# Low half of the down weights: an accumulating DMA onto the negated high half in place of VectorE's subtraction

## The chip, the cores and the metric

The kernel runs on 1 core of one Trainium2 chip. The metric is the device time of one execution in microseconds (us); lower is better.

## What is computed

Two layers over 512 latent tokens of width 1024, all in float32. Every layer is a macaron: a gated feed-forward, a token mixer, a second gated feed-forward, each after an RMS norm with shift and scale, each added to the stream `h` through a gate. Layer 0 mixes by a grouped two-dimensional Fourier transform, layer 1 by a convolution module. Cut to what matters:

```python
D_MODEL, SEQ, DEPTH, D_FF = 1024, 512, 2, 2816
def swiglu(h, w_in, w_out):
    g, u = jnp.split(h @ w_in, 2, axis=-1)
    return (jax.nn.silu(g) * u) @ w_out
for i in range(DEPTH):
    m = split(silu(c) @ w_mod[i] + b_mod[i], 9)
    h = h + 0.5 * m[2] * swiglu(modulate(rms_norm(h), m[0], m[1]), w_ff_in[i, 0], w_ff_out[i, 0])
    h = h + m[5] * mixer_i(modulate(rms_norm(h), m[3], m[4]))
    h = h + 0.5 * m[8] * swiglu(modulate(rms_norm(h), m[6], m[7]), w_ff_in[i, 1], w_ff_out[i, 1])
```

The change concerns `w_out`, the "down" weights, 2816 x 1024 in each of four feed-forwards.

## The kernel before

**Precision by halves.** A product of float32 operands is made from three matmuls in the reduced type `fp32r`: each operand is split into a high half (the value rounded to `fp32r`) and a low half (the value less its high half), and TensorE adds high x high, low x high and high x low into one PSUM bank (`product`, lines 1545 to 1547, for the down weights; `in_chunk`, lines 1670 to 1677, for the up weights). For weights, ScalarE writes the high half (`w_hi`) and VectorE subtracts it from the raw tile to make the low half (`w_lo`).

**Tiling.** The feed-forwards are called FFA and FFB (layer 0), FFC and FFD (layer 1). Each is cut into NI = 11 slices of 256 hidden columns. Slice `i` needs two "up" units (two chunks of gate and up weights, 128 x 2048 each) and one "down" unit (128 x 2048, that is 1 MB). Step `i` of a feed-forward on TensorE is: up chunk 0 of slice `i`, up chunk 1 of slice `i`, in some steps a small sum for the modulation (`mod_sum`, lines 1553 and 1555), then the down products of slice `i-1` over eight output chunks. Steps run from 1 to 10; the down products of slice 10 are a last round of half-width matmuls (128x256), after which the next stage begins.

**Order of the work.** Everything is in raw Bass: each engine has its own instruction list in program order and waits on counting semaphores. Three pairs of buffers `w_hi[b]`, `w_lo[b]` rotate; `raw_pair` has two slots for up weights, `raw_down` is one buffer for down weights, and `raw_mod` holds two halves of modulation weights. In a step:

- SyncE's queue (`ff_step`, `ff_down` line 425, `mod_loads` line 437, pairs at lines 405 and 406) issues, in this order: the two halves of an up pair, once VectorE has made the low half that frees the slot; the load of the next down unit, once `s_w` says that the low half of the one before it is made; and in steps with a modulation unit two 1 MB loads of `w_mod`. A wait there holds all that is queued behind it.
- ScalarE (`ff_step`, line 653 for `down_hi`): the high half of down unit `i-1`, SiLU and high half of the product of chunk 0 (lines 788, 792), the next up unit's high half (line 800), `mod_hi` (line 660), the same for chunk 1. In the last step, 10, `down_hi` of unit 10 stands in the place of the first next up unit, ahead of `mod_hi` and of chunk 1.
- VectorE (`ff_step`): `down_lo` (line 1008), eight operations that accumulate the modulation (`mod_mac`, lines 1020 and 1025), product and its low half for chunk 0 (1208, 1212), the next up unit's low half (992), `mod_lo` (1031), chunk 1, `mod_row` (1048), eight updates of `h` from the PSUM banks (1218; half-width in the last round, 1225), another low half of an up unit.
- GpSimd is idle in the feed-forwards; it adds squares for the norms between them (lines 588, 593) and taps in the convolution.

TensorE waits on `s_w[b]` for a unit's low half, on `s_p` for the product, and in `down` from output chunk 4 on for the update of `h` that frees the bank (`s_h`). With a modulation unit it waits, ahead of the down products, for `mod_lo`. Step 1 of FFA is special: TensorE also transposes modulation rows (line 1563) between its up chunks, and VectorE runs `gate_columns` right after `down_lo`.

Of the kernel before, what the change touches and what calls it, by code (L numbers as in the profile page):

```python
# [29 lines left out]
F32 = mybir.dt.float32  # L30
F32R = mybir.dt.float32r
ALU = mybir.AluOpType
ACT = mybir.ActivationFunctionType
# [6 lines left out]
def hybrid_backbone(nc, x, c, w_mod, b_mod, w_ff_in, w_ff_out, fnet_w_out, fnet_b_out, conv_w_in,  # L40
# [7 lines left out]
    NI = FF // (2 * P)  # L48
# [51 lines left out]
    UP, DOWN, DOWN_LAST, FIRST = {}, {}, {}, {}  # L100
# [70 lines left out]
    with ctx:  # L171
# [3 lines left out]
        def sem(name):  # L175
            return ctx.enter_context(nc.semaphore(name))
# [6 lines left out]
        w_hi = [sb(f"w_hi{b}", [P, 16, P], F32R) for b in range(3)]  # L183
# [123 lines left out]

        s_w_hi = [sem(f"w_hi_ready{b}") for b in range(3)]
        s_w = [sem(f"w_ready{b}") for b in range(3)]

        s_mod_mac = sem("mod_accumulated")
        s_head_sum = sem("head_summed")
# [259 lines left out]
        def _(pool):  # L572
# [10 lines left out]
            def square_add(n, hf, o):  # L583
# [6 lines left out]
                else:  # L590
# [2 lines left out]
                    pool.tensor_tensor(sq_sum[:, hs], sq_sum[:, hs], tmp_a[:, o % 2, hs],  # L593
                                       ALU.add).then_inc(s_half_add[hf], 1)

            def ff_square_adds(n):
                for hf in range(2):
                    for o in range(1, KD - 1):
                        square_add(n, hf, o)

            def project_square_adds(n):
                for o in range(1, KD - 2):
                    for hf in range(2):
                        square_add(n, hf, o)
                for hf in range(2):
                    square_add(n, hf, KD - 2)

            ff_square_adds(1)
            project_square_adds(2)
            ff_square_adds(3)  # L610
            ff_square_adds(4)
            adds = 0
            for ch in range(KD):
# [24 lines left out]
            pool.wait_ge(s_merge, KD + 1)  # L638
            pair_lo(WO_UNITS[CONV][0], PAIR[CONV] + 4, 0)
            project_square_adds(6)  # L640


        @block.scalar
        def _(act):
# [6 lines left out]
            def down_hi(b, loads):  # L651
                act.wait_ge(s_down_in, loads)
                act.activation(w_hi[b][:], raw_down[:], ACT.Copy).then_inc(s_w_hi[b], 1)  # L653

            def mod_hi(unit, sum_before=False):
                act.wait_ge(s_mod_mac, unit * 8 + 8)
# [330 lines left out]
        def _(dve):  # L987
# [14 lines left out]
                if part == 1:  # L1002
                    ins.then_inc(s_w[b], 1)

            def down_lo(unit):
                b, use = unit
                dve.wait_ge(s_w_hi[b], use + 1)
                dve.tensor_tensor(w_lo[b][:], raw_down[:], w_hi[b][:].bitcast(F32),  # L1008
                                  ALU.subtract).then_inc(s_w[b], 1)

            def mod_mac(unit, half_ready, rows):

                for k in range(KD):
# [217 lines left out]

            def ff_step(f, i, par, unit, last_step, next_unit, after_down):

                down_lo((DOWN[f][0], i + (DOWN[f][1] - 1)))
                if after_down is not None:
                    after_down()
                if unit is not None:
                    mod_mac(unit, mod_half_ready(i * 16 + 16 * (FF_UNIT0[f] - HEAD + 2)), ring_rows)
                if unit is not None and after_down is not None:
                    mod_lo(unit)  # L1240
                gated(f, i, 0, par)
                if last_step:
                    down_lo(DOWN_LAST[f])
                else:
                    next_lo(f, i, 0, par)
                if unit is not None and after_down is None:
                    mod_lo(unit)
                gated(f, i, 1, par)
                if unit is not None:
                    mod_row(unit)  # L1250
                for d in range(KD):
                    flush(f, i - 1, d)
                if not last_step:
                    next_lo(f, i, 1, par)
                elif next_unit is not None:
                    pair_lo(next_unit[0], next_unit[1], 0)
# [796 lines left out]
```

## Time and profile before

| | |
|---|---|
| Time, median of 3 runs | 1851.21 us (1850.47 to 1852.03) |
| Profiled execution, first to last instruction (its span) | 1854.0 us; the page shows no time of its own besides |
| TensorE matmul busy | 1803.4 us (97%) |
| VectorE busy | 1198.1 us (65%) |
| ScalarE busy | 619.6 us (33%) |
| GpSimd busy | 171.7 us (9%) |
| DMA engines' mean busy share | 36.5% for the loads' queue, 128 GB/s over the span |
| TensorE's granted clock, mean | 0.989 of full |

Engine names in the rows: PE is TensorE's matmul, PEld its weight load, DVE is VectorE, ACT ScalarE, POOL GpSimd, SPq SyncE's queue of DMA issues. A row of a timeline gives start, duration, engine, line and operation, and in brackets how long the engine had been idle and who ended that. A row of groups gives count, busy time, mean of one in ns, and the idle time just before. Matmul durations overlap, since matmuls are pipelined: in the steady state one starts every 0.23 us.

### The profile page before, as it was taken

How to read it: one execution, taken by the hardware profiler on the slowest of the kernel's cores; microseconds unless marked ns; L12 is line 12 of the kernel's file. 1: busy time of each engine (PE TensorE's matmuls, PEld its weight loads, DVE VectorE, ACT ScalarE, POOL GpSimd, SP SyncE). 2: the span in 40 equal slices, each digit the busy share in tenths (PEclk: the TensorE clock that was granted, in tenths of full speed). 3: DMA queues.
4: the chain of work that ended last, by engine and by line, in shares of the span. 5: the costliest groups of instructions: out<-in, count | busy, mean ns of one | idle time of the engine just before them, and what ended most of it. 6: DMA issues, size and time to landing. Idle time of an engine off the chain costs nothing.

```text
span 1854.0 us, 22066 instructions
## 1 busy us (share of the span) xinstructions
PE 1803.4 (97%) x8604; PEld 1486.5 (80%) x8604; DVE 1198.1 (65%) x1541; ACT 619.6 (33%) x796; POOL 171.7 (9%) x148
## 2 busy tenths in 40 slices
PE   5899999998999999999999999999999999999999
PEld 2688888888898888888988888889764898888888
DVE  5876767667867676666676766547798555444454
ACT  2522222234342223222432222225776542222221
POOL 0000000002110000000200000002995200000000
PEclk8999999998999999999999999999999999999999
DMA  7753634431436354363154353411120321313201
GB/s 279 273 201 114 212 127 155 185 113 47 136 114 227 114 176 164 122 218 114 69 196 145 140 200 113 136 68 46 46 91 25 116 88 69 136 68 113 90 23 69
DMA packets 160395, 238.10 MB, mean 128 GB/s; under 512 B 3805, under 2 KB 110509, under 8 KB 160204
## 3 DMA queue, kind: packets, MB, share of 16 engines
q1 hardware_dynamic: 160016, 236.99, 36.5%
q8 instruction: 43, 0.70, 0.2%
q10 hardware_dynamic: 316, 0.23, 0.0%
q14 instruction: 20, 0.16, 0.0%
HBM read 235.11 MB, written 2.10 MB: 128 GB/s over the span
## 4 chain that ended last, share of the span: by engine, by line
PE 84%; DVE 6%; POOL 4%; ACT 3%; DMA 1%; issue 1%; SPq 0%; POOLq 0%; DVEq 0%; ACTq 0%
PE bank L1670 15%; PE bank L1672 15%; PE bank L1677 15%; PE bank L1545 10%; PE bank L1547 10%; PE bank L1546 10%; POOL tmp_c L628 3%; DVE mod_acc L1025 2%; PE bank L1927 1%; DVE w_lo L992 1%; PE bank L1617 1%; PE bank L1615 1%; PE bank L1619 1%; DMA raw_pair<-in_w_mod 1%; POOL sq_sum L593 1%
## 5 line engine op out<-in xcount | busy, mean ns | idle before, releaser
L1670 PE MATMUL bank<-a_hi,w_hi 128*128 128x512 f32 x1408 | 551.9, 392 | 6.2 <-ACT a_hi L686 4.7
L1672 PE MATMUL bank<-a_hi,w_lo 128*128 128x512 f32 x1408 | 548.9, 390 | 0.0
L1677 PE MATMUL bank<-a_lo,w_hi 128*128 128x512 f32 x1408 | 434.5, 390 | 1.3 <-DVE a_lo L1100 1.2
L1670 PEld LDWEIGHTS bank<-a_hi,w_hi 128*128 128x128 f32 x1408 | 265.0, 188 | 63.4 <-issue 6.3
L1218 DVE SCALAR_TENSOR_TENSOR h<-bank,half_gate,h 128x512 f32<-128x512 f32 x320 | 233.3, 745 | 121.7 <-PE bank L1547 121.1
L1677 PEld LDWEIGHTS bank<-a_lo,w_hi 128*128 128x128 f32 x1408 | 264.6, 188 | 57.3 <-DVE a_lo L1100 2.3
L1672 PEld LDWEIGHTS bank<-a_hi,w_lo 128*128 128x128 f32 x1408 | 264.9, 188 | 56.2 <-issue 1.4
L1545 PE MATMUL bank<-p_hi,w_hi 128*128 128x512 f32 (+1 forms) x768 | 289.5, 377 | 1.5 <-DVE h L1225 0.9
L1547 PE MATMUL bank<-p_lo,w_hi 128*128 128x512 f32 (+1 forms) x768 | 287.5, 374 | 0.0
L1546 PE MATMUL bank<-p_hi,w_lo 128*128 128x512 f32 (+1 forms) x768 | 287.4, 374 | 0.0
L992 DVE TENSOR_TENSOR w_lo<-raw_pair,w_hi 128x2048 fp32r<-128x2048 f32 x102 | 235.4, 2308 | 51.8 <-ACT w_hi L800 47.9
L788 ACT ACTIVATE tmp_a<-bank 128x512 f32<-128x512 f32 x88 | 52.6, 598 | 606.4 <-PE bank L1677 595.7
L1208 DVE TENSOR_TENSOR tmp_b<-tmp_a,bank 128x512 f32<-128x512 f32 x88 | 60.5, 687 | 281.0 <-ACT tmp_a L788 281.0
L653 ACT ACTIVATE w_hi<-raw_down 128x2048 fp32r<-128x2048 f32 x44 | 84.4, 1918 | 273.8 <-PE bank L1547 269.9
L1025 DVE SCALAR_TENSOR_TENSOR mod_acc<-raw_mod,silu_c,mod_acc 128x512 f32<-128x512 f32 x224 | 170.1, 760 | 8.6
L1545 PEld LDWEIGHTS bank<-p_hi,w_hi 128*128 128x128 f32 x768 | 146.8, 191 | 31.0 <-DVE h L1225 2.6
L1546 PEld LDWEIGHTS bank<-p_hi,w_lo 128*128 128x128 f32 x768 | 146.9, 191 | 25.4
L1547 PEld LDWEIGHTS bank<-p_lo,w_hi 128*128 128x128 f32 x768 | 146.8, 191 | 25.5
L800 ACT ACTIVATE w_hi<-raw_pair 128x2048 fp32r<-128x2048 f32 x80 | 152.1, 1902 | 0.0
L588 POOL TENSOR_TENSOR sq_sum<-tmp_a 128x256 f32<-128x256 f32 x10 | 7.9, 798 | 1241.0 <-ACT tmp_a L705 1241.0
L1008 DVE TENSOR_TENSOR w_lo<-raw_down,w_hi 128x2048 fp32r<-128x2048 f32 x44 | 100.6, 2286 | 8.8 <-ACT w_hi L653 8.7
L1212 DVE TENSOR_TENSOR p_lo<-tmp_b,p_hi 128x512 fp32r<-128x512 f32 x88 | 60.9, 692 | 58.7 <-ACT p_hi L792 58.7
(197 smaller groups left out, 1849.2 us busy)
## 6 DMA issues: line engine op xcount, KB each, us to landing
raw_pair<-in_w_ff_in SPq DMA_DIRECT2D x88, 1024.0 KB, 7.0
raw_mod<-in_w_mod SPq DMA_DIRECT2D x66, 1024.0 KB, 8.4
raw_down<-in_w_ff_out SPq DMA_DIRECT2D x44, 1024.0 KB, 8.6
raw_pair<-in_conv_w_in SPq DMA_DIRECT2D x8, 1024.0 KB, 6.8
raw_pair<-in_w_mod SPq DMA_DIRECT2D x6, 1024.0 KB, 16.0
raw_pair<-in_fnet_w_out SPq DMA_DIRECT2D x4, 1024.0 KB, 6.1
raw_pair<-in_conv_w_out SPq DMA_DIRECT2D x4, 1024.0 KB, 6.7
raw_mod<-in_x SPq DMA_DIRECT2D x4, 512.0 KB, 5.6
```

What stands on the lines that cost most here:

```text
L653: act.activation(w_hi[b][:], raw_down[:], ACT.Copy).then_inc(s_w_hi[b], 1)
L800: act.activation(w_hi[b][:], raw_pair[pair % 2][:, :, ch, :], ACT.Copy).then_inc(s_w_hi[b], 1)
L992: dve.tensor_tensor(w_lo[b][:], raw_pair[pair % 2][:, :, j, :], w_hi[b][:].bitcast(F32), ALU.subtract).then_inc(s_w[b], 1)
L1008: dve.tensor_tensor(w_lo[b][:], raw_down[:], w_hi[b][:].bitcast(F32), ALU.subtract).then_inc(s_w[b], 1)
L1025: dve.scalar_tensor_tensor(out=mod_acc[:], in0=rows(k), scalar=silu_c[:, k:k + 1], in1=mod_acc[:], op0=ALU.mult, op1=ALU.add).then_inc(s_m ...
L1218: dve.scalar_tensor_tensor(out=h[:, d], in0=ps[4 + d % 4][:], scalar=half_gate[:, f, d:d + 1], in1=h[:, d], op0=ALU.mult, op1=ALU.add).the ...
L1545: pe.matmul(bank, wh, xh, start=start, stop=False, skip_group_check=True)
L1546: pe.matmul(bank, wl, xh, start=False, stop=False, skip_group_check=True)
L1547: return pe.matmul(bank, wh, xl, start=False, stop=stop, skip_group_check=True)
L1670: pe.matmul(ps[banks + s][:], tile_hi, a_hi[:, k], start=k == 0, stop=False, skip_group_check=True)
L1672: pe.matmul(ps[banks + s][:], tile_lo, a_hi[:, k], start=False, stop=False, skip_group_check=True)
L1677: ins = pe.matmul(ps[banks + s][:], w_hi[b][:, s * KD + k], a_lo[:, k], start=False, stop=k == KD - 1, skip_group_check=True)
```

## The change

ScalarE writes the negated high half into `w_lo` right after the high half; GpSimd then issues a DMA from `raw_down` onto `w_lo` with `accum_op=add`, waits for it to land, and only then raises `s_w`. VectorE's `down_lo` is gone.

```diff
+        s_minus = sem("minus_hi_ready")
+        s_low = sem("low_half_accumulated")
...
+            def down_low(f):
+
+                for i in range(NI):
+                    b, use = DOWN_LAST[f] if i == NI - 1 else (DOWN[f][0], DOWN[f][1] + i)
+                    n = NI * f + i
+                    pool.wait_ge(s_w_hi[b], use + 1)
+                    pool.wait_ge(s_minus, n + 1)
+                    pool.dma_start(w_lo[b][:].bitcast(F32).rearrange("p a n -> p (a n)"),
+                                   raw_down[:].rearrange("p a n -> p (a n)"), accum_op=ALU.add).then_inc(s_low, 16)
+                    pool.wait_ge(s_low, 16 * (n + 1))
+                    pool.sem_inc(s_w[b], 1)
...
+            down_low(0)
             ff_square_adds(1)
             project_square_adds(2)
+            down_low(1)
             ff_square_adds(3)
+            down_low(2)
             ff_square_adds(4)
...
             project_square_adds(6)
+            down_low(3)
...
             def down_hi(b, loads):
                 act.wait_ge(s_down_in, loads)
                 act.activation(w_hi[b][:], raw_down[:], ACT.Copy).then_inc(s_w_hi[b], 1)
+                act.activation(w_lo[b][:], raw_down[:], ACT.Copy, scale=-1.0).then_inc(s_minus, 1)
...
-            def down_lo(unit):
-                b, use = unit
-                dve.wait_ge(s_w_hi[b], use + 1)
-                dve.tensor_tensor(w_lo[b][:], raw_down[:], w_hi[b][:].bitcast(F32),
-                                  ALU.subtract).then_inc(s_w[b], 1)
...
             def ff_step(f, i, par, unit, last_step, next_unit, after_down):
 
-                down_lo((DOWN[f][0], i + (DOWN[f][1] - 1)))
...
-                if last_step:
-                    down_lo(DOWN_LAST[f])
-                else:
+                if not last_step:
                     next_lo(f, i, 0, par)
```

The order of the instructions on ScalarE in the last step of FFA, before:

```order
L653 ACTIVATE w_hi<-raw_down 128x2048 [waits down_loaded,chunk_for_h_ready]
L788 ACTIVATE tmp_a<-bank 128x512 [waits gate_up_ready]
L792 ACTIVATE p_hi<-tmp_b 128x512 [waits product_ready]
L653 ACTIVATE w_hi<-raw_down 128x2048 [waits down_loaded]
L660 ACTIVATE mod_acc_hi<-mod_acc 128x512 [waits mod_accumulated]
L788 ACTIVATE tmp_a<-bank 128x512 [waits gate_up_ready]
L792 ACTIVATE p_hi<-tmp_b 128x512 [waits product_ready]
```

and now (the line numbers are those of the changed file, 19 higher here):

```order
L671 ACTIVATE w_hi<-raw_down 128x2048 [waits down_loaded,chunk_for_h_ready]
L672 ACTIVATE w_lo<-raw_down 128x2048
L807 ACTIVATE tmp_a<-bank 128x512 [waits gate_up_ready]
L811 ACTIVATE p_hi<-tmp_b 128x512 [waits product_ready]
L671 ACTIVATE w_hi<-raw_down 128x2048 [waits down_loaded]
L672 ACTIVATE w_lo<-raw_down 128x2048
L679 ACTIVATE mod_acc_hi<-mod_acc 128x512 [waits mod_accumulated]
L807 ACTIVATE tmp_a<-bank 128x512 [waits gate_up_ready]
L811 ACTIVATE p_hi<-tmp_b 128x512 [waits product_ready]
```

Two copies are added; the second `down_hi` stands, as before, ahead of `mod_hi` (660, now 679) and of the second SiLU.

VectorE in step 1 of FFA, from the second up unit's low half to the gate, before:

```order
L992 TENSOR_TENSOR w_lo<-raw_pair,w_hi 128x2048 [waits w_hi_ready1]
L1048 SCALAR_TENSOR_TENSOR mod_rows<-bank,ident,mod_rows 36x512 [waits mod_rows_updated,mod_summed]
L1031 TENSOR_TENSOR mod_acc_lo<-mod_acc,mod_acc_hi 128x512 [waits mod_hi_ready]
L1008 TENSOR_TENSOR w_lo<-raw_down,w_hi 128x2048 [waits w_hi_ready2]
L1048 SCALAR_TENSOR_TENSOR mod_rows<-bank,ident,mod_rows 36x512 [waits mod_rows_updated,mod_summed]
L1064 TENSOR_TENSOR mod<-bank,bmod 128x4x2 [waits mod_transposed]
```

and now:

```order
L1011 TENSOR_TENSOR w_lo<-raw_pair,w_hi 128x2048 [waits w_hi_ready1]
L1061 SCALAR_TENSOR_TENSOR mod_rows<-bank,ident,mod_rows 36x512 [waits mod_rows_updated,mod_summed]
L1044 TENSOR_TENSOR mod_acc_lo<-mod_acc,mod_acc_hi 128x512 [waits mod_hi_ready]
L1061 SCALAR_TENSOR_TENSOR mod_rows<-bank,ident,mod_rows 36x512 [waits mod_rows_updated,mod_summed]
L1077 TENSOR_TENSOR mod<-bank,bmod 128x4x2 [waits mod_transposed]
```

The subtraction no longer stands between `mod_lo` and the second `mod_row`.

GpSimd's list, which before went from the constants straight to the squares of the first norm, now has the eleven accumulating DMAs of FFA ahead of them:

```order
L583 AFFINE_SELECT ident<-ident 128x128
L605 DMA w_lo<-raw_down 128x2048 [waits minus_hi_ready,w_hi_ready2]
L605 DMA w_lo<-raw_down 128x2048 [waits low_half_accumulated,minus_hi_ready,w_hi_ready2] x9
L605 DMA w_lo<-raw_down 128x2048 [waits low_half_accumulated,minus_hi_ready,w_hi_ready0]
L590 TENSOR_TENSOR sq_sum<-tmp_a 128x256 [waits low_half_accumulated,half_square_ready0]
L595 TENSOR_TENSOR sq_sum<-sq_sum,tmp_a 128x256 [waits half_squares_added0,half_square_ready0] x5
```

Each DMA waits for the one before it to have landed.

## Rows read from the trace of the kernel before

**Rows 1.** The page's first line
```profile
span 1854.0 us, 22066 instructions
```
**Rows 2.** Busy time in a stretch, FFD: PE, PEld, DVE, ACT, POOL, clock, DMA, GB/s
```profile
1550.00:1810.00 260.00, 260.00 (x1149) 215.36 (x1148) 122.24 (x120) 63.94 (x56) 0.00 (x0) 1.00 0.25 84
```
**Rows 3.** Groups by line: the subtraction and the high half of the down weights
```profile
L1008 DVE TENSOR_TENSOR w_lo<-raw_down,w_hi 128x2048 fp32r<-128x2048 f32 x44 | 100.6, 2286 | 8.8 <-ACT w_hi L653 8.7
L653 ACT ACTIVATE w_hi<-raw_down 128x2048 fp32r<-128x2048 f32 x44 | 84.4, 1918 | 273.8 <-PE bank L1547 269.9 <-DMA raw_down<-in_w_ff_out 3.9
```
**Rows 4.** Timeline of an ordinary step of FFD: start us, duration us
```profile
1704.51 1.92 ACT L653 ACTIVATE w_hi<-raw_down 128x2048 fp32r<-128x2048 f32 x1 [7.17 <-PE bank L1547]
...
1707.58 0.37 SPq L405 DMA_DIRECT2D raw_pair<-in_w_ff_in  x1
...
1709.78 0.37 SPq L425 DMA_DIRECT2D raw_down<-in_w_ff_out  x1
...
1725.99 0.39 PE L1545 MATMUL bank<-p_hi,w_hi 128*128 128x512 f32 x1
```
**Rows 5.** Time from issue to landing: raw_down by tile, then the page's deepest queue
```profile
DMA to landing us min/median/max: 4.8/8.6/10.8
...
raw_pair<-in_w_mod SPq DMA_DIRECT2D x6, 1024.0 KB, 16.0
```
**Rows 6.** Timeline of an ordinary step of FFA, with a modulation unit
```profile
148.83 1.92 ACT L653 ACTIVATE w_hi<-raw_down 128x2048 fp32r<-128x2048 f32 x1 [7.67 <-PE bank L1547]
...
170.77 0.39 PE L1545 MATMUL bank<-p_hi,w_hi 128*128 128x512 f32 x1
```
**Rows 7.** Timeline of the last step of FFA
```profile
380.73 1.92 ACT L653 ACTIVATE w_hi<-raw_down 128x2048 fp32r<-128x2048 f32 x1 [7.59 <-PE bank L1547]
...
383.70 0.37 SPq L405 DMA_DIRECT2D raw_pair<-in_fnet_w_out  x1
...
386.31 5.54 DVE L1025 SCALAR_TENSOR_TENSOR mod_acc<-raw_mod,silu_c,mod_acc 128x512 f32<-128x512 f32 x7
...
396.01 0.61 ACT L660 ACTIVATE mod_acc_hi<-mod_acc 128x512 fp32r<-128x512 f32 x1
398.35 0.68 DVE L1031 TENSOR_TENSOR mod_acc_lo<-mod_acc,mod_acc_hi 128x512 fp32r<-128x512 f32 x1
402.29 0.40 PE L1553 MATMUL bank<-mod_acc_hi,ones_r 128*36 128x512 f32 x1
```
**Rows 8.** Timeline of the last step of FFB
```profile
851.47 0.37 SPq L405 DMA_DIRECT2D raw_pair<-in_w_ff_in  x1
...
870.05 0.40 PE L1553 MATMUL bank<-mod_acc_hi,ones_r 128*36 128x512 f32 x1
```
**Rows 9.** Timeline of the last step of FFC
```profile
1226.16 0.37 SPq L405 DMA_DIRECT2D raw_pair<-in_conv_w_in  x1
...
1244.94 0.60 ACT L788 ACTIVATE tmp_a<-bank 128x512 f32<-128x512 f32 x1 [4.59 <-PE bank L1677]
...
1247.56 2.21 DVE L1218 SCALAR_TENSOR_TENSOR h<-bank,half_gate,h 128x512 f32<-128x512 f32 x3
...
1250.18 0.39 PE L1545 MATMUL bank<-p_hi,w_hi 128*128 128x512 f32 x1
```
**Rows 10.** Timeline of the last step of FFD, to its last round
```profile
1802.35 1.92 ACT L653 ACTIVATE w_hi<-raw_down 128x2048 fp32r<-128x2048 f32 x1 [7.09 <-PE bank L1547]
...
1834.79 0.28 PE L1545 MATMUL bank<-p_hi,w_hi 128*128 128x256 f32 x1
```
**Rows 11.** Timeline of step 1 of FFA
```profile
85.90 1.91 ACT L653 ACTIVATE w_hi<-raw_down 128x2048 fp32r<-128x2048 f32 x1
...
89.59 0.40 PE L1555 MATMUL bank<-mod_acc_lo,ones_r 128*36 128x512 f32 x1
91.18 0.74 DVE L1048 SCALAR_TENSOR_TENSOR mod_rows<-bank,ident,mod_rows 36x512 f32<-36x512 f32 x1
103.82 0.39 PE L1545 MATMUL bank<-p_hi,w_hi 128*128 128x512 f32 x1
```

## The prediction, made before the changed kernel had run

> **What bounds the kernel now.** I read the busy times by stretch first, then the groups by line, then the timelines of single steps; the span is 1854.0 us [rows 1]. In a stretch of nearly eight steps of FFD, TensorE is busy for 260.00 of 260.00 us while VectorE is busy for 122 [rows 2]. So inside the feed-forwards time comes only out of TensorE's own work, and an engine that supplies it costs nothing until it is late. The groups show what the change takes away: 44 subtractions of 2.286 us on VectorE, 100.6 us in all; and what it copies: 44 high halves of 1.92 us on ScalarE, before which ScalarE had been idle for 273.8 us, nearly always until TensorE was done [rows 3]. The question is therefore not how much VectorE saves, but whether the new path (negated copy, DMA, its landing) still ends before TensorE wants the unit, and what stands in a queue behind it.
>
> **The margin of an ordinary step.** In FFD the high half starts at 1704.51; with a second copy of 1.92 it is done at 1708.35, and TensorE takes the first down product at 1725.99 [rows 4]. Call A the time from there until the accumulating DMA has landed and GpSimd has raised `s_w`. It is hidden up to A = 17.6 us. In a step of FFA with a modulation unit it is 170.77 - 152.67 = 18.1 us [rows 6]; in step 1 of FFA 103.82 - 89.72 = 14.1 us [rows 11].
>
> **The price of A.** No row shows an accumulating DMA, nor any DMA issued by GpSimd. Plain loads of 1 MB give the bounds. Alone, one lands 4.8 us after its issue; the median down load takes 8.6 us [rows 5], because it stands behind two halves of an up pair: from the pair's first issue at 1707.58 to 1709.78 + 8.6 = 1718.4 three loads take 10.8 us [rows 4]. So the first costs 4.8 and each further 1 MB (10.8 - 4.8) / 2 = 3.0 us. From below, A is 4.8 us: a load of 1 MB and nothing more. From above I take 16.0, the longest median of a 1 MB load [rows 5]; a slow adder has no row, and is a rival. An accumulation reads two operands of 1 MB, so I count it as two loads: alone 4.8 + 3.0 = 7.8 us. In an ordinary step the pair of 2 MB is issued just before it, so all of it is done 4.8 + 3 x 3.0 = 13.8 us after the pair's issue, at 1707.58 + 13.8 = 1721.4. That is A = 13.0, and 4.6 us of the margin are left: ordinary steps cost nothing. I take this value, between the ends, since it is the pattern of rows 4 with one more load in it.
>
> The Trainium skill, Collectives: The Full Stack, "The bandwidth ceiling", says that a reducing DMA is slower than a copy because it reads two sources, not because the add costs cycles. No row here tests it. It puts a reducing engine at about 15.5 GB/s (31 for two engines), so 16 engines would take an estimated 4.2 us for this 1 MB where I have 6.0; the sum below would then come to about +6 us.
>
> **What the change delays behind the DMA.** SyncE's queue issues the next down load only when `s_w` is raised, and the modulation loads after it. In an ordinary step with A = 13 the down load goes out at 165.7 and lands by 170.5, two modulation loads 6 us later; the next high half is wanted at about 182 (148.83 [rows 6] and a step of 33). That is hidden, and so is the second copy on ScalarE, which idles for 7 us there [rows 4].
>
> The **last step of each feed-forward** is different, because two down units pass through one raw buffer in it: accumulate unit 9, load unit 10, copy twice, accumulate again. ScalarE waits for that load ahead of `mod_hi` and of the second SiLU.
> - FFA: the pair goes out at 383.70, the accumulation ends at 397.5, the load (alone, 4.8) lands at 402.3, two copies end at 406.1, `mod_hi` (0.61) and `mod_lo` (0.68) end at 407.4. TensorE wants `mod_lo` at 402.29 [rows 7]: **+5.1 us**. Before, `mod_lo` was done at 399.03. The second accumulation, 7.8 us plus up to 2 for the modulation loads beside it, ends by 416, before the last round (some 11 us after the sum, plus the 5.1).
> - FFB: 851.47 + 13.8 + 4.8 + 3.84 + 1.29 = 875.2 against 870.05 [rows 8]: **+5.2 us**.
> - FFC has no modulation unit in its last step. Copies end at 1226.16 + 13.8 + 4.8 + 3.84 = 1248.6, so the second SiLU, at 1244.94 before, is 3.7 late; VectorE's first update of `h` moves from 1247.56 to 1251.2 and ends at 1252.0, where TensorE's fifth output chunk wants the bank at 1250.18 [rows 9]: **+1.8 us**.
> - FFD has no next pair: 1802.35 + 3.84 + 7.8 + 4.8 + 3.84 + 7.8 = 1830.4, before the last round at 1834.79 [rows 10]: **0**, with 4.4 us left.
>
> **What it gives back.** Only one subtraction lies near TensorE's path: in step 1 of FFA it stands before the `mod_row` for which the transposes wait. The sum that `mod_row` reads ends at 89.99 and `mod_row` starts at 91.18 [rows 11]: without the subtraction it starts 1.1 us earlier, **-1.1 us**. The other 43 are covered by TensorE's work and save nothing. GpSimd's norm adds come after the last accumulation, which ends before them: 0.
>
> **Sum:** 5.1 + 5.2 + 1.8 + 0 - 1.1 = +11.0, that is 1865.0 us on the profiled span. The median of the runs is 2.8 us below that span, so I forecast 1851.2 + 11.0 = **1862.2 us**. With A = 16 and a lone accumulation of 11: FFA and FFB 8.2 each (A - 7.8), FFC 4.8, FFD 2, the four first steps 1.9 each (all taken as FFA's), less 1.1: +30. With a lone accumulation of 4.8 and 8.6 behind the pair: 0.8 + 0.8 - 1.1, about +0.5.
>
> **Rivals.**
> - *Slow adder: every step stalls.* If the add halves the DMA's rate, A passes 17.6 us and TensorE waits 40 times, not four. At A = 20: 25 steps of FFA to FFC with a modulation unit x 1.9 + 11 others x 2.4 = 74; four first steps x 5.9 = 24; the ends 12.2 + 12.2 + 15 (FFC, its second accumulation 15 alone) + 10 (FFD) = 49; less 1.1: **+146, 1997 us**. For it: a DMA that computes has no row, and each microsecond beyond 17.6 costs about 45 us. Against it: the 4.6 us left. 28%.
> - *GpSimd is held up when it builds the DMA.* In steps with a modulation unit VectorE runs eight accumulations (0.48 + 5.54 us) at just that time [rows 7]. If GpSimd got no turn until they end, A grows by up to 6 there: ends of FFA and FFB 11 each, FFC 4, ordinary steps of A = 19 about 25 x 0.9 = 22, three first steps 15, less 1.1: **+62, about 1913 us**. It would be worst in FFA to FFC and absent in FFD, which has no such unit. For it: two-operand work fills VectorE there; against it: GpSimd did nothing in these stretches [rows 2], so no row shows either engine held up by the other. 10%. The Trainium skill, SBUF — State Buffer, "Who interferes with whom", states the rule: VectorE instructions with two SBUF inputs, or in a two-port mode, share ports with GpSimd, and a DMA that GpSimd builds can be starved of them. No run here shows it yet.
> - *The DMA is quick: not slower.* If an accumulation costs no more than a load, A is 8.6 beside the pair and the ends of FFA to FFC nearly vanish; the point that decides is A = 7.8 + 1 or so, at which 1.1 us of gain pays for them. Time **1851 us**, within 0.2%. A gain beyond 0.2% (3.7 us) would need a wait on VectorE that I haven't found. 17%, of which 3% faster.
> - That the change does nothing is excluded by the instruction order: the subtraction is gone on VectorE and GpSimd alone raises the semaphore.
>
> **How the numbers follow.** Forecast 45%, slow adder 28%, GpSimd held up 10%, quick 17%. About 0.2% (3.7 us) is what a measurement of this kernel can tell from no change. Faster 3%; within it 12% (the quick case, less 2% at its upper edge); slower 85%. The forecast's own range is 1856 to 1881. The range for 8 in 10 goes down to 1851, the quick case, and up to 1990, nearly the slow adder at A = 20; slower adders, some 15%, lie above it, and 3% below. The likeliest time stays 1862.2.
>
> **What would show it.** The profile after should have: VectorE's busy time lower by about 100 us and ScalarE's higher by about 84; ordinary steps of 32.6 to 33.1 us as before, with an accumulation landing some 13 us after the second copy; TensorE idle for about 5 us before the modulation sum in the last steps of FFA and FFB, on VectorE's `mod_lo`, itself behind ScalarE's wait for the down load; some 2 us in FFC, nothing in FFD; and transposes 1 us earlier in step 1 of FFA. I am wrong if TensorE waits for `w_lo` in ordinary steps (slow adder, or, if in those with a modulation unit alone, GpSimd held up), or if `mod_lo` is in time in the last step of FFA (quick).

## The result, and the profile after

| | before | after |
|---|---|---|
| Time, median | 1851.62 us (1850.47 to 1854.95, 4 runs) | 1867.83 us (1865.33 to 1870.33, 4 runs) |
| Ratio to before | | 1.0086, 95% interval 1.0074 to 1.0099 |
| Span of the profiled execution | 1854.0 us | 1868.5 us |

The changed kernel is slower by 16.2 us, 0.9%. (The kernel before stands here with one run more than in the table ahead of the prediction, hence 1851.62 us and not 1851.21.) Lines of the page of the changed kernel, whose columns are those of the page before; the last two are DMA issues with KB each and median us to landing:

```profile
span 1868.5 us, 22177 instructions
PE 1805.6 (97%) x8604; PEld 1485.3 (79%) x8604; DVE 1100.8 (59%) x1497; ACT 698.6 (37%) x840; POOL 209.8 (11%) x192
...
q1 hardware_dynamic: 160016, 236.99, 38.1%
q0 software_dynamic: 6336, 46.14, 11.9%
...
raw_down<-in_w_ff_out SPq DMA_DIRECT2D x44, 1024.0 KB, 5.0
w_lo<-raw_down POOLq DMA_DIRECT2D x44, 1024.0 KB, 12.2
```

VectorE lost 97 us of work and ScalarE gained 79. The new queue q0 takes 11.9% of the DMA engines' time. The down load now lands after 5.0 us, not 8.6 [rows 5], because it no longer stands behind an up pair: it is issued when the accumulation, which shared the engines with that pair, is over.

The same stretch of FFD as in [rows 2], in the busy times by stretch of the changed kernel:

```profile
1550.00:1810.00 260.00, 260.00 (x1149) 215.28 (x1148) 103.90 (x112) 78.37 (x64) 6.88 (x8) 1.00 0.44 121
```

TensorE is busy for 260.00 of 260.00 us, as before: ordinary steps lost nothing. What TensorE waited for, in all, times and longest, from the waits of the changed kernel:

```profile
PE bank L1563 <- DVE mod_acc_lo L1044: 12.1, 4, 5.3
...
PE bank L1555 <- DVE h L1231: 2.1, 1, 2.1
...
PE bank L1573 <- DVE mod_rows L1061: 1.8, 2, 1.0
```

The first is the modulation sum that waits for `mod_lo`, 5.3 us in FFA and again in FFB; before, that operation's waits came to 1.5 us in all, none of it in these two steps. The second is the update of `h` in FFC. The third came to 3.0 us before. The chain of waits of the changed kernel in the last step of FFA (start, duration, what) shows how `mod_lo` gets late:

```profile
377.47 1.92 ACT w_hi L671
379.39 1.81 ACT w_lo L672
381.74 12.73 DMA w_lo<-raw_down
394.54 4.81 DMA raw_down<-in_w_ff_out
399.37 1.91 ACT w_hi L671
401.28 1.80 ACT w_lo L672
```

Then come these rows of the timeline, ScalarE, VectorE and TensorE, to the first matmul of the last round:

```profile
402.99 0.61 ACT L679 ACTIVATE mod_acc_hi<-mod_acc 128x512 fp32r<-128x512 f32 x1
...
403.63 0.69 DVE L1044 TENSOR_TENSOR mod_acc_lo<-mod_acc,mod_acc_hi 128x512 fp32r<-128x512 f32 x1 [12.57 <-ACT mod_acc_hi L679]
...
404.47 0.61 PE L1563 MATMUL bank<-mod_acc_hi,ones_r 128*36 128x512 f32 x1 [5.28 <-DVE mod_acc_lo L1044]
417.76 0.28 PE L1555 MATMUL bank<-p_hi,w_hi 128*128 128x256 f32 x1
```

It is the chain that the prediction wrote down, each part within 0.4 us of its term. One thing is not in it. From the modulation sum to the last round it is 417.76 - 404.47 = 13.3 us; before, it was 413.67 - 402.29 = 11.4. The busy times by stretch say why, in the column after POOL, TensorE's granted clock. First the changed kernel, behind the wait in FFA, behind that in FFB, and behind that in FFC:

```profile
404.00:409.00 5.00, 4.53 (x12) 3.47 (x13) 3.02 (x5) 4.00 (x5) 0.48 (x1) 0.54 0.93 192
409.00:414.00 5.00, 5.00 (x24) 4.14 (x23) 2.37 (x4) 0.00 (x0) 0.00 (x0) 1.00 0.13 26
...
879.00:884.00 5.00, 4.72 (x13) 3.58 (x14) 2.83 (x5) 3.92 (x4) 0.29 (x1) 0.59 0.91 184
...
1261.00:1265.00 4.00, 3.70 (x10) 2.95 (x11) 2.98 (x5) 2.15 (x3) 0.00 (x0) 0.62 0.97 197
```

and the kernel before, at the same place of FFA:

```profile
404.00:409.00 5.00, 5.00 (x24) 4.13 (x23) 3.89 (x6) 3.77 (x4) 0.00 (x0) 1.00 0.00 0
```

At 0.54 of full TensorE spends most of those 5 us at its lower level of 1.2 GHz, and issues 12 matmuls where it issued 24. Around each of the three waits the clock fell, and each cost about 1.9 us beyond the wait.

### The profile page after: what moved, and what is told of

Read it like the earlier page. It is cut to its first block, busy times and chain, and to the rows that moved or that the text cites. A ratio compares the mean times of both kernels' runs of the same rounds, so it can differ in the third digit from the quotient of the medians.

```text
span 1868.5 us, 22177 instructions
## 1 busy us (share of the span) xinstructions
PE 1805.6 (97%) x8604; PEld 1485.3 (79%) x8604; DVE 1100.8 (59%) x1497; ACT 698.6 (37%) x840; POOL 209.8 (11%) x192
## 3 DMA queue, kind: packets, MB, share of 16 engines
q0 software_dynamic: 6336, 46.14, 11.9%
## 4 chain that ended last, share of the span: by engine, by line
PE 81%; DVE 6%; ACT 4%; POOL 4%; DMA 4%; issue 1%; SPq 0%; POOLq 0%; DVEq 0%; ACTq 0%
PE bank L1687 14%; PE bank L1680 14%; PE bank L1682 14%; PE bank L1555 10%; PE bank L1557 9%; PE bank L1556 9%; POOL tmp_c L645 3%; DMA w_lo<-raw_down 2%; PE bank L1937 1%; DVE mod_acc L1038 1%; PE bank L1625 1%; DVE w_lo L1011 1%; PE bank L1627 1%; PE bank L1629 1%; DMA raw_pair<-in_w_mod 1%
## 5 line engine op out<-in xcount | busy, mean ns | idle before, releaser
L605 POOL DMA_DIRECT2D w_lo<-raw_down x44 | 38.0, 865 | 1406.3 <-ACT w_lo L672 1406.3
L645 POOL TENSOR_TENSOR tmp_c<-tmp_c,raw_down 128x512 f32<-128x512 f32 x67 | 97.9, 1461 | 9.6
## 6 DMA issues: line engine op xcount, KB each, us to landing
w_lo<-raw_down POOLq DMA_DIRECT2D x44, 1024.0 KB, 12.2
```

The costliest lines, as they stand in the source:

```text
L645: pool.tensor_tensor(acc, acc, pool_term[:, term % TERMS], ALU.add).then_inc(s_pool_tap, 1)
```

## The experiments

Times are medians; the kernel before stood at 1851.0 to 1851.5 us in the same jobs. The changed kernel itself was not run in them: its 1867.83 us (ratio 1.0086) come from the first job, so differences to it of 1 to 2 us are not clear of noise. Diffs are against the changed kernel, save in the last, and leave out the renumbering of a counter.

| run | time, us | ratio to before (95%) |
|---|---|---|
| e1 unit 9 by VectorE | 1848.88 | 0.9986 (0.9977 to 0.9996) |
| e2 unit 10 by VectorE | 1868.59 | 1.0094 (1.0077 to 1.0112) |
| e3 down load ahead of the pair | 1850.69 | 0.9997 (0.9987 to 1.0006) |
| e4 `mod_hi` first | 1863.57 | 1.0067 (1.0050 to 1.0084) |
| e5 filler matmuls | 1863.69 | 1.0065 (1.0048 to 1.0081) |
| e6 second chunk first | 1858.28 | 1.0034 (1.0022 to 1.0045) |
| e7 copy without add | 1858.55 | one run |
| e8 two accumulations | 1999.28 | one run |
| e9 units 9 and 10 by VectorE | 1850.50 | 0.9993 (0.9984 to 1.0002) |
| e10 as e1 | 1849.19 | 0.9988 (0.9979 to 0.9997) |
| e11 no DMA, subtraction later | 1853.02 | 1.0010 (1.0001 to 1.0019) |

### e1: unit 9 back on VectorE

```diff
-                    down_hi(DOWN[f][0], i * 16 + 16 * TAIL[FF_PHASE[f]])
+                    down_hi(DOWN[f][0], i * 16 + 16 * TAIL[FF_PHASE[f]], not last_step)
...
+                if last_step:
+                    down_lo((DOWN[f][0], i + (DOWN[f][1] - 1)))
...
+                    if i == NI - 2:
+                        continue
```

> In each feed-forward unit 9 (the one whose low half is made at the start of the last step) goes back to VectorE's subtraction; the other ten units of each keep the negated copy and the accumulating DMA. My theory (the whole loss sits in the last steps, in the chain accumulate unit 9, load unit 10, two copies, ahead of ScalarE's mod_hi and second SiLU): the load of unit 10 goes out some 9 us earlier, TensorE's waits of 5.3, 5.3 and 2.1 us go, and with them the 1.9 us more that each of those last rounds lasted; time 1850 us (1848 to 1853). Rival (the loss comes from all the 40 DMAs, by traffic or by stolen time in ordinary steps): 36 of 40 are left, so at least 1865 us.

Measured: 1848.88 us. Taking 4 of the 44 DMAs away gives all of the loss back, with 40 left in place. The three waits are gone from TensorE's list. The rival is out: the 36 DMAs of ordinary steps, and the four second ones of the last steps, do not make the loss. It is even 2.3 us below the kernel before, more than the 1.1 that I had accounted for (see e10).

### e2: unit 10 back on VectorE

```diff
-                    down_hi(DOWN_LAST[f][0], 16 * (TAIL[FF_PHASE[f]] + NI))
+                    down_hi(DOWN_LAST[f][0], 16 * (TAIL[FF_PHASE[f]] + NI), False)
...
-                if not last_step:
+                if last_step:
+                    down_lo(DOWN_LAST[f])
+                else:
                     next_lo(f, i, 0, par)
```

> The other half of the last step: unit 10 (the last one, converted inside the last step) goes back to VectorE, unit 9 keeps the DMA. My theory: the chain up to the landing of unit 10 is the same, and VectorE's subtraction of 2.3 us now stands ahead of mod_lo and of the second product in place of ScalarE's copy of 1.9 us, so nothing is won: 1867 us (1865 to 1869), with the same three waits. Rival (the second accumulation is what TensorE waits for): its 7 us go from each last step, and the time is 1853 us or less.

Measured: 1868.59 us, no gain. The waits of this kernel name the same culprit, nearly unchanged:

```profile
PE bank L1574 <- DVE mod_acc_lo L1053: 11.6, 4, 5.2
```

So in this order of work TensorE does not wait for the second accumulation. What counts is when the raw buffer comes free after the first.

### e3: the DMA engines to itself

```diff
+                late = isinstance(i, int) and i == NI - 1
-                if load_up is not None:
+                if load_up is not None and not late:
...
                 ff_down(f, i)
+                if load_up is not None and late:
+                    sp.wait_ge(s_w[UP[f][1][0]], i + (UP[f][1][1] + 1))
+                    load_up()
```

> Only SyncE's order in the last step of each feed-forward is changed: the down load first, then the next pair. My theory: the accumulation of unit 9 has the DMA engines to itself and lands about 7 us after its issue instead of 12.4 to 13.0, so the load of unit 10 and mod_hi come 5.5 to 6 us earlier, just in time: waits of 0 to 0.3 us, time 1850 us (1848 to 1853), and the pair still lands before ScalarE wants it. Rival (the DMA lasts 12 us because the add is slow, not because of the pair beside it): it still lands after 12 us, the waits stay, and the time stays at 1867 us.

Measured: 1850.69 us. In the timeline of this kernel GpSimd issues the accumulation of unit 9 in FFA, and SyncE the load that waits for its landing:

```profile
382.14 0.86 POOL L609 DMA_DIRECT2D w_lo<-raw_down  x1 [32.20 <-ACT w_lo L676]
```
```profile
389.23 0.37 SPq L427 DMA_DIRECT2D raw_down<-in_w_ff_out  x1
389.64 0.47 SPq L407 DMA_DIRECT2D raw_pair<-in_fnet_w_out  x1
```

That is 7.1 us, against 12.8 in the changed kernel. The accumulation is not slow in itself; 5.7 us of its time was the pair that SyncE had issued 0.9 to 1.3 us before it. All 44 subtractions are still on the DMA path here, and the loss is gone.

### e4 and e6: ScalarE's order

e4 moves only `mod_hi`:

```diff
                 gated(f, i, 0, par)
                 if last_step:
-
+                    if unit is not None:
+                        mod_hi(unit)
                     down_hi(DOWN_LAST[f][0], 16 * (TAIL[FF_PHASE[f]] + NI))
                 else:
                     next_hi(f, i, 0, par)
-                if unit is not None and not sum_first:
-                    mod_hi(unit)
+                    if unit is not None and not sum_first:
+                        mod_hi(unit)
```

> Only ScalarE's order in the last step is changed: mod_hi ahead of the wait for the down load of unit 10 instead of behind it. My theory: in FFA and FFB the modulation sum is in time again (5.3 us each go) but the second SiLU is still late, as in FFC, and TensorE waits about 1.4 us for VectorE's first update of h there; FFC keeps its 2.1 us. Time 1859 us (1856 to 1862). Rival (TensorE waits for the low half itself, or for the DMA engines, and mod_lo is only a label): 1867 us as before.

Measured: 1863.57 us, better by 4 where I expected 9. The wait for the modulation sum went, and a longer one than I had worked out came in its place:

```profile
407.99 0.77 PE L1556 MATMUL bank<-p_hi,w_hi 128*128 128x512 f32 x1 [3.31 <-DVE mod_rows L1062]
```

I had the next wait on the update of `h` before the fifth output chunk. There is an earlier one: before the fourth, TensorE waits for `mod_row`, which VectorE does only after the second product and so after the late SiLU. The wait of 3.3 us also cost clock: the 5 us from 410 to 415 ran at 0.63. From ScalarE's first high half of the last step to the first matmul of the last round it was 39.21 us in FFA where the kernel before had 32.94, that is 6.3 more, of which 3.0 are not the wait. The theory's direction holds (the order on ScalarE matters), the place of the next wait was wrong.

FFB of the same kernel shows that the clock does not always follow. TensorE waited 2.15 us there, and in the 4 us behind it the clock stayed at 1.00:

```profile
879.14 0.47 PE L1556 MATMUL bank<-p_hi,w_hi 128*128 128x512 f32 x1 [2.15 <-DVE mod_rows L1062]
```
```profile
880.00:884.00 4.00, 4.00 (x19) 3.30 (x18) 2.83 (x5) 0.92 (x2) 0.00 (x0) 1.00 0.66 133
```

The same stretch of the step was 35.38 us, 2.4 more than before: the wait and 0.3 us.

e6 moves all of the second chunk:

```diff
                 gated(f, i, 0, par)
-                if last_step:
-
-                    down_hi(DOWN_LAST[f][0], 16 * (TAIL[FF_PHASE[f]] + NI))
-                else:
+                if not last_step:
                     next_hi(f, i, 0, par)
                 if unit is not None and not sum_first:
                     mod_hi(unit)
                 gated(f, i, 1, par)
+                if last_step:
+                    down_hi(DOWN_LAST[f][0], 16 * (TAIL[FF_PHASE[f]] + NI))
```

> Only ScalarE's order in the last step is changed: mod_hi and the whole second chunk (SiLU and product) ahead of the wait for the down load of unit 10. My theory: TensorE's waits for the modulation sum and for the updates of h go; in their place the copies of unit 10 come later and the second accumulation (7 us alone) ends after the last round could start: some 2 to 3 us late in FFA, FFB, FFC and FFD each, plus up to 1.9 us of clock where the wait is long. Time 1860 us (1856 to 1865), and FFD, which lost nothing before, now waits too. Rival (the last step has slack everywhere but in ScalarE's order): all waits go, 1850 us.

Measured: 1858.28 us. The waits of this kernel (all, times, longest), and the timeline in FFD:

```profile
PE bank L1554 <- POOLq L608: 8.3, 4, 2.3
```
```profile
1836.97 0.40 PE L1554 MATMUL bank<-p_hi,w_hi 128*128 128x256 f32 x1 [2.31 <-POOLq L608]
```

Four waits of some 2 us, one in each feed-forward, now for GpSimd's `s_w` of unit 10: FFD, which had lost nothing, waits as well. Behind the wait in FFD the 4 us from 1837 to 1841 ran at 0.57. Both reorderings of ScalarE that were tried trade one wait for another; only taking the pair out of the chain (e3) or the first accumulation (e1) removed the loss.

### e5: is the rest the clock?

```diff
+                        if isinstance(i, int) and i == NI - 1:
+                            for _ in range(22):
+                                pe.matmul(ps[MOD_BANK][:, 0:P], ones[:], mean_w[:], start=True, stop=True,
+                                          skip_group_check=True)
                         mod_sum(unit)
```

> The changed kernel with 22 short matmuls (ones by mean_w, 128 columns, into the idle modulation bank) on TensorE before the modulation sum in the last steps of FFA and FFB, where it waits 5.3 us for mod_lo; FFC is left alone. My theory (after such a wait the granted clock falls, 0.54 to 0.59 in the 5 us behind it, and that costs about 1.9 us more per end): with TensorE kept busy the clock stays at 1.00 behind the wait, and the two last rounds start 1.9 us earlier each: 1864 us (1862 to 1866) against 1867.8. Rival (the rounds are slow because the second accumulation and the modulation loads disturb them, and the lower clock has another cause): no gain, 1867 to 1869 us.

Measured: 1863.69 us, 4.1 below the changed kernel, though the two intervals (1.0048 to 1.0081 and 1.0074 to 1.0099) still touch. TensorE's work until the sum, its remaining wait, and the first matmul of the last round, in the timeline of this kernel; below, its clock behind the wait:

```profile
400.39 5.08 PE L1750 MATMUL bank<-mean_w,ones 128*128 128x128 f32 x44
...
406.10 0.42 PE L1563 MATMUL bank<-mod_acc_hi,ones_r 128*36 128x512 f32 x1 [0.63 <-DVE mod_acc_lo L1044]
417.49 0.28 PE L1555 MATMUL bank<-p_hi,w_hi 128*128 128x256 f32 x1
```
```profile
404.00:409.00 5.00, 4.37 (x27) 3.61 (x26) 2.95 (x5) 4.13 (x5) 0.86 (x1) 1.00 0.88 237
```

`mod_lo` is as late as ever and TensorE computes things nobody reads, yet the clock stays at 1.00 and from the sum to the last round it is 11.4 us again, as before. The DMA engines are as busy there as in the changed kernel (0.88 and 0.93), so they are not what slowed the rounds. The clock is the missing term.

The two medians alone would not show this. From ScalarE's first high half of the last step to the first matmul of the last round, e5 is shorter than the changed kernel by 1.6 us in FFA (38.67 against 40.29) and 2.1 in FFB (38.05 against 40.13), which is the filler's doing. It is also shorter by 2.9 us in FFC (33.58 against 36.44), where there is no filler: the accumulation came free after 11.9 us there and not 13.1, so the wait was 0.84 us and not 2.1, and the clock stayed at 1.00. That part is chance.

### e7: what the add costs

```diff
-                                   raw_down[:].rearrange("p a n -> p (a n)"), accum_op=ALU.add).then_inc(s_low, 16)
+                                   raw_down[:].rearrange("p a n -> p (a n)")).then_inc(s_low, 16)
```

> The DMA copies raw_down onto w_lo without adding, so the low half is left out of the result. It prices the add. My theory (an accumulation is two loads' worth of reading): a lone copy lands some 2 to 3 us earlier than the accumulation's 6.9 to 7.0 us, that is after 4.5 to 5 us, and beside an up pair after 9 to 10 instead of 12.2; the last steps then lose 5 to 8 us in all instead of 18.6: 1855 us (1851 to 1860). Rival (the 7 us are GpSimd's way of issuing a DMA and the add is free): the same 7.0 and 12.2 us, and 1867 us.

Measured: 1858.55 us in one run. The last steps lost 3.9, 4.3, 0 and 0 us, 8.2 in all. Minimum, median and maximum to landing, in this kernel and in e6, whose DMAs accumulate; each stands under the rows of the issuing line:

```profile
L605 POOL DMA_DIRECT2D w_lo<-raw_down x44: 527/527/675, 88.6 to 1822.4; - x44
DMA to landing us min/median/max: 4.4/9.8/11.1
```
```profile
L605 POOL DMA_DIRECT2D w_lo<-raw_down x44: 859/859/1007, 88.8 to 1829.9; - x44
DMA to landing us min/median/max: 6.9/12.2/13.2
```

The add costs 2.5 us alone and 2.4 beside a pair; GpSimd also spends 0.86 us on issuing it where a copy takes 0.53. The queues' shares of the DMA engines' time say where it goes. The copies, with the same packets and bytes as the accumulations, take

```profile
q0 software_dynamic: 6336, 46.14, 6.0%
```

of the engines' time, against 11.9% in the changed kernel. By 44 DMAs in spans of 1856.7 and 1868.5 us that is 2.5 us of all 16 engines for a copy and 5.1 for an accumulation, twice as much and 2.5 us more; a load of 1 MB, by q1 of the kernel before, takes 3.0. (These are estimates from the shares.) What is left until landing when alone is 1.8 to 1.9 us in all three (4.4 - 2.5, 6.9 - 5.1, 4.8 - 3.0), so GpSimd's way of issuing is not the price; the engines' time is. The Trainium skill, Collectives: The Full Stack, "The bandwidth ceiling", puts a reduction at two reads for a copy's one and adds nothing for the sum itself. The direction agrees. Twice the engines' time is consistent with that rule and does not prove it: no run here separates the second read from the add.

### e8: the edge of an ordinary step

```diff
+                    if i < NI - 2:
+                        pool.wait_ge(s_low, 16 * m)
+                        pool.dma_start(w_lo[b][:].bitcast(F32).rearrange("p a n -> p (a n)"),
+                                       raw_down[:].rearrange("p a n -> p (a n)"), accum_op=ALU.add).then_inc(s_low, 16)
+                        m += 1
...
```

> In steps 1 to 9 of each feed-forward the accumulation is done twice, one after the other (the low half then holds the raw value once too often); the last steps are as in the changed kernel. It looks for the edge of the margin of an ordinary step: 17.6 us in FFD, 18.1 in a step with a modulation unit, 14 to 15 in first steps. The second, without a pair beside it, should add 7.3 us to the 12.7 of the first, so A is 20 us. My theory: every ordinary step now waits, 2 us each and 5.5 in first steps, and TensorE's clock falls behind each wait, 1 to 2 us more: 32 x 3.5 + 4 x 7 = +140, so 2005 us (1950 to 2050). Rival (the margin is wider than I think, since TensorE's waits push the next accumulation back as well): within 20 us of the changed kernel.

Measured: 1999.28 us in one run. The waits of this kernel, then two in its timeline, and the clock behind each of the two:

```profile
PE bank L1561 <- POOLq L614: 80.1, 33, 6.2
```
```profile
218.68 0.49 PE L1561 MATMUL bank<-p_hi,w_hi 128*128 128x512 f32 x1 [1.89 <-POOLq L614]
255.38 0.50 PE L1561 MATMUL bank<-p_hi,w_hi 128*128 128x512 f32 x1 [1.72 <-POOLq L614]
```
```profile
221.00:226.00 5.00, 5.00 (x18) 4.03 (x17) 1.66 (x3) 0.00 (x0) 0.00 (x0) 0.75 1.03 405
258.00:263.00 5.00, 5.00 (x24) 4.14 (x23) 2.76 (x4) 0.00 (x0) 0.00 (x0) 1.00 1.04 408
```

33 waits of 2.4 us on average appear, 80.1 in all, and the time rises by 131.5 us. In the steps that wait, TensorE is ready for the unit 18.4 us after the end of the second copy (17.9 in FFD, 13.3 to 15.3 in first steps), and A is 19.5 to 21.0. So the margin of 17.6 to 18.1 us is real, and a chain that misses it by 2 us costs the kernel 7%.

The other 51 us are more than half as much again. The clock behind the first of the two waits was 0.75, behind the second 1.00: some waits cost clock and some do not. Over the whole run the mean granted clock was 0.965, against 0.987 in the changed kernel. An estimate from that: 3.5% of 1997.3 us less 1.3% of 1868.5 us is some 46 us, most of the 51.

### e9, e10, e11: what there is to gain

e9 is e1 with unit 10 on VectorE as well.

> Both units of the last step (9 and 10) go back to VectorE; the 36 ordinary ones keep the DMA. It tests what the DMAs of ordinary steps cost, with nothing of the change left in the last steps. My theory: nothing, and step 1 of FFA gives its 1.1 us: 1850 us (1848.5 to 1851.5), the same as e1. Rival (ordinary DMAs cost a little each, hidden so far under the noise): 1853 us or more.

> The kernel of e1 once more, beside the others on one chip, since it came out 0.14% below the kernel before, where only 1.1 us (0.06%) are accounted for. My theory: the rest was chance, from how the granted clock fell in the norms; the ratio is between 0.9985 and 1.000 and the same as e9's within 0.1%. Rival (a real gain of 2.3 us): 0.9986 again and below e9.

e11 is the kernel before, without any accumulating DMA, and with this edit:

```diff
-                down_lo((DOWN[f][0], i + (DOWN[f][1] - 1)))
-                if after_down is not None:
+                if after_down is None:
+                    down_lo((DOWN[f][0], i + (DOWN[f][1] - 1)))
+                else:
                     after_down()
...
                 if unit is not None and after_down is not None:
                     mod_lo(unit)
+                if after_down is not None:
+                    down_lo((DOWN[f][0], i + (DOWN[f][1] - 1)))
                 gated(f, i, 0, par)
```

> The kernel before, with one edit: in step 1 of FFA VectorE's subtraction of the down unit is moved behind gate_columns and the modulation, ahead of the first product. There is no accumulating DMA at all. My theory: it has all that the change can give, since the subtraction no longer stands before mod_row: TensorE's wait there falls from 2.0 to 0.9 us, 1.1 us (0.06%), 1850 us. Rival (VectorE's other 43 subtractions cost time too, by the port they share or by delays that no row shows): e1 and e9 are faster than this by 0.1% or more.

Measured, with the kernel before at 1851.48 us in the same job: e9 1850.50, e10 1849.19, e11 1853.02.

e9 is 1.0 us below before, as expected: 36 DMAs in ordinary steps cost nothing measurable. e11 is a miss: slower by 1.5 us, and e9 and e10 are faster than it by 0.14% and 0.21%, which I had named as the sign of the rival. The waits of TensorE in e11:

```profile
PE bank L1548 <- DVE mod_rows L1048: 2.6, 1, 2.6
...
PE bank L1566 <- DVE mod_rows L1048: 1.8, 2, 1.0
```

The wait before the transposes fell from 3.0 to 1.8 us as planned. But the subtraction, moved later, now delays the products of step 1 and with them the next `mod_row`, and TensorE waits 2.6 us for that where it had waited 0.4. These 2.2 us more, less the 1.2 saved, account for most of the 1.5, and for most of the distance to e9 too; so e11 does not measure what the other 43 subtractions cost, and the level of e9 speaks against a price for them. In step 1 of FFA VectorE has no room for the subtraction anywhere before the down products, so here removing it is worth more than moving it. That is the whole gain of the change that I could account for, about 1 us.

e10 repeats e1 and again comes out below before, by 2.3 us. Its interval and that of e1 lie just under 1. That is 1.2 us more than I had accounted for. The runs' mean granted clocks settle most of it. In the job of e9 and e10, the runs with a mean clock of 0.993 had a median of 1850.1 us for the kernel before (6 of 27 runs), 1849.2 for e9 (3 of 11) and 1849.0 for e10 (7 of 11); in e1's job it was 1849.8 (3 of 19) and 1848.6 (6 of 10). So at one and the same clock the gain is 0.9 to 1.2 us, which is the 1.15 of step 1, and the rest of the distance between the medians is how often a run met that clock. Whether unit 10's path has a part in that is open. In the profiles the granted clock in the stretches around the norms after FFB and FFC is 1.00 and 1.00 in e1 and e10, and 0.98 and 0.97 in e9. It is 1.00 in one of them in e11 too, which has no DMA, so the profiles do not show it as an effect of unit 10's path either.

## Why the prediction was right, and what it left out

The forecast was 1862.2 us, a range of 1851 to 1990 and 85% for slower; measured were 1867.83. The direction and the mechanism were right: the loss sits in the last steps, in the chain that was written down. The size was 5.6 us too small, for want of one term.

- *Ordinary steps cost nothing:* right. TensorE is full in them, e9 is level with the kernel before, and e8 found the edge where the margin said it would be.
- *A = 13.0 us:* right, in part by luck. In FFA the negated copy ends at 379.39 + 1.81 = 381.2, and the load behind the accumulation goes out at 394.54: 13.3. The pattern "one more load behind the pair" gave the sum, though the lone price was too high: 6.9 us to landing (7.0 to 7.1 with its hand-over) where I had 7.8. By the engines' times of e7, 1.8 + 3.0 + 3.0 + 5.1, all three would be done an estimated 12.9 us after the pair's issue; measured were 14.1 in FFA, from 380.45 to 394.54. So the accumulation's own price was put too high and something beside the pair too low, and the two errors nearly cancelled. Where the other 1.2 us come from is not shown.
- *The last steps:* right in place and in size. The waits are 5.3, 5.3, 2.1 and 0 us where I had 5.1, 5.2, 1.8 and 0. e1 and e3 show that the first accumulation and the pair beside it make them, e2 that the second does not.
- *Step 1 of FFA, -1.1 us:* right. The wait there is 0.84 us where it was 1.99, so 1.15 less.
- *The sum:* too small, and its failing step is "the waits are the price", which puts the clock at nothing. I added up how late each chain came, +11.0. The changed kernel's waits less the gain come to 5.3 + 5.3 + 2.1 - 1.15 = 11.5. TensorE's clock behind each wait is a term that I left out: from ScalarE's first high half of the last step to the first matmul of the last round it was 32.94 us in FFA before and 40.29 after, 7.35 more, of which the wait is 5.3; the same difference is 7.2 in FFB, 4.0 in FFC and 0 in FFD. That makes 18.5 - 1.15 = 17.4 us against 16.2 measured by the medians and 14.5 between the two profiled spans. e5 shows the term by itself: with TensorE kept busy, the 13.3 us from the sum to the last round are 11.4 again, and FFA and FFB are 1.6 and 2.1 us shorter. What is left over, 1.2 us by the medians, is less than the spread of single runs (1850.47 to 1854.95 before, 1865.33 to 1870.33 after), in which the norms meet different clocks.
- *Slow adder, 28%:* wrong for this DMA, by e7 and by the 6.9 us alone. That my price for its case, 1997 us at A = 20, lies so near e8's 1999 is luck. My sum had 98 us of waits in 40 steps, four of them last steps that stood in the ends once more; e8 has 80. It had 49 us for the ends, which e8 leaves as they were in the changed kernel, and nothing for the clock, some 51 us.
- *GpSimd held up by VectorE, 10%:* no sign of it. In the last step of FFA GpSimd issues at 381.74, in the middle of VectorE's string of modulation work, in 0.86 us, the same as in FFC without that work; the accumulation lands after 12.73 us there and 13.02 in FFC. I had taken the Trainium skill, SBUF — State Buffer, "Who interferes with whom", too broadly. It says that a VectorE instruction with two inputs takes only the read side of the shared ports, and infers that building a DMA needs the write side, so seven of the eight operations of that string would not hold GpSimd up. The trace agrees in so far as the 0.86 us are the same; no run here shows a case in which GpSimd is held up.
- *Quick DMA, 17%:* what it would have taken is e3's 7 us, which was not to be had beside the pair. Even a plain copy was free only after 9.6 to 10.5 us there and still lost 8.2 us (e7).

## What to carry to other kernels

Work taken off an engine that TensorE does not wait for gives nothing back, however much it is (97 us here gave about 1), so judge such a change by the latency of what replaces it: find the one step where two units pass through the same buffer, write the chain down in order of time, and compare it with when TensorE wants the end. Before blaming a slow DMA, look at what was issued just before it: moving one pair of loads behind the dependent load (e3) took it from 12.7 us to 7 and removed the whole loss. And when a chain does miss TensorE, the wait is not the whole price: a slower clock may come with it. Here that was about 1.9 us in each of the three ends of the changed kernel, 0.3 and 3.0 in two ends of e4, and about 1.5 per wait in e8, so give it a range and not a number.

## What I had not expected of the hardware

- A wait of only 2.1 us in FFC was followed by a granted clock of 0.62 over the next 4 us, as waits of 5.3 us were (0.54 and 0.59 over 5 us), and all three cost about 1.9 us. It is not a rule of the wait's length: a wait of 1.89 us in e8 was followed by 0.75, one of 2.15 us in e4 by 1.00. Short matmuls in the wait held it at 1.00 (e5). Why some short waits cost clock and others not is open.
- An accumulating DMA of 1 MB within SBUF, issued by GpSimd, lands 6.9 us after its issue when alone, a copy 4.4. Both land 5.3 to 5.4 us later at the median beside a 2 MB pair of loads (12.2 and 9.8), though another engine issues that pair into another buffer.
- An accumulation takes twice the DMA engines' time of a copy of the same bytes: 11.9% against 6.0% of the span for 44 of them.
